# Up projections of two MLPs and of a SwiGLU feed-forward computed from un-normed x, with the norm's factor applied to the product

### What is the reference?

```python
# first block, layers 0 and 1 ("mlp0": latents and context, 512 tokens; "mlp1": latents, 256 tokens)
def modulate(h, shift, scale):
    return h * (1 + scale) + shift
def squared_relu_mlp(h, w1, w2):                      # D_FF = 4096
    return jnp.square(jax.nn.relu(h @ w1)) @ w2
x = x + g2 * squared_relu_mlp(modulate(rms_norm(x, norm_mlp[i]), sh2, sc2), mlp_w1[i], mlp_w2[i])

# second block ("ffn": latents, 256 tokens)
def modulate_2(t, gain, shift, scale):
    return rmsnorm(t, gain) * (1 + scale) + shift
def swiglu(h, w_ffn_in, w_ffn_out):                   # D_FF_2 = 2816
    a, b = split_cols(h @ w_ffn_in, (D_FF_2, D_FF_2))
    return (jax.nn.silu(a) * b) @ w_ffn_out
x = x + g2 * swiglu(modulate_2(x, norm2_g[layer], sh2, sc2), w_ffn_in[layer], w_ffn_out[layer])
```

### Which lines change?

For a group computed "early", TensorE multiplies the weights with the gain times x, without r, and carries two more columns, the shift vectors of the two sides (latents, context): width 258 instead of 256. VectorE then copies the column of the shift product to a small tensor and multiplies the bank by r; ScalarE applies relu or silu with that column as bias; in the MLPs VectorE squares, in the feed-forward it forms (b r + shift) times silu(a). The first MLP has only its first two groups made so, each as two products, one per side (latents, context), and the rest as before, its lead of three groups now starting at group 2; the second MLP has all 32 groups and the feed-forward all 44 made so, and these two no longer build `h_hi` and `h_lo`. The rounded early operands are made chunk by chunk during the residual add. The "ss" matmuls come after the first early product, the `ada_block`s beside these two norms after group 1, and `keep_busy` is no longer called around the three entries. The order in which VectorE and ScalarE serve groups and split weight parts is rewritten.

```diff
--- before.py
+++ after.py
...
-                "ffn": sq.rearrange("p a b -> p (a b)").rearrange("p (a b) -> p a b", b=LAT)}
-        relu["mlp1"] = arena[:, relu_at:relu_at + 3 * LAT].rearrange("p (a b) -> p a b", b=LAT)
+                "ffn": slab[:, FFN_RELU:FFN_RELU + 4 * LAT].rearrange("p (a b) -> p a b", b=LAT)}
...
+        EARLY = {"mlp0": 2, "mlp1": FF // P, "ffn": FF2 // P}
+        early_hi, early_lo = {}, {}
+        for name, sides, at in (("mlp0", SIDES, 12800), ("mlp1", 1, DC * TOK), ("ffn", 1, 0)):
+            assert at + 2 * sides * DC * EARLY_PITCH <= parts_at
+            early_hi[name] = split_tensor(f"{name}_early_hi", sides * DC, EARLY_PITCH, at=at)
+            early_lo[name] = split_tensor(f"{name}_early_lo", sides * DC, EARLY_PITCH, at=at + sides * DC * EARLY_PITCH)
...
+                first = start
+                if lead:
+                    made = [(m, part_of(m, 0, kc), open_group(tag(m))) for m in range(start, start + PARTS)]
+                    keep_busy(made[0][2], idle[0])
+                    ready = set()
+                    def lead_triple(k, m, q, b):
+                        if between:
+                            between(k, m)
+                        if q not in ready:
+                            ready.add(q)
+                            part_ready(q)
+                        return triple(b, q, 0, k, m)
+                    for k in range(stagger):
+                        for m, q, b in made[:-1]:
+                            lead_triple(k, m, q, b)
+                    for k in range(stagger):
+                        lead_triple(k, *made[-1])
+                    for k in range(stagger, kc - 2):
+                        for m, q, b in made:
+                            lead_triple(k, m, q, b)
+                    for m, q, b in made:
+                        lead_triple(kc - 2, m, q, b)
+                        close(lead_triple(kc - 1, m, q, b), tag(m))
+                    first = start + PARTS
...
+            def early(name, weights, groups, then=None):
+                sides, per = early_hi[name].shape[1] // DC, WEIGHTS[weights][1] // P
+                hi, lo = early_hi[name], early_lo[name]
+                for m in groups:
+                    mi = m % per
+                    if mi == 0:
+                        n, entry = len(stream), [weights, m // per, None]
+                        stream.append(entry)
+                    q = len(parts)
+                    parts.append([n, mi * DC * P, DC * P, (weights, m)])
+                    if mi == per - 1:
+                        entry[2] = len(parts)
+                    part_ready(q)
+                    for s in range(sides):
+                        t = early_tag(weights, m, s, sides)
+                        b = open_group(t)
+                        for k in range(DC):
+                            if m == 0:
+                                pe.wait_ge(*early_count("ready", name, k * sides + s + 1))
+                            wh, wl, c = w_hi[:, q % PARTS, k, :], w_lo[:, q % PARTS, k, :], s * DC + k
+                            mm(b[:, 0:LAT + 2], wh, hi[:, c, 0:LAT + 2], start=k == 0, stop=False)
+                            mm(b[:, 0:LAT + 2], wh, lo[:, c, 0:LAT + 2], start=False, stop=False)
+                            ins = mm(b[:, 0:LAT + 2], wl, hi[:, c, 0:LAT + 2], start=False, stop=k == DC - 1)
+                        close(ins, t)
+                        if m == 0 and s == 0:
+                            norm(name, sides * LAT, False)
+                    if then:
+                        then(m)
+                return n
...
-            def mlp(n, width, idle):
+            def mlp(n, width):
                 hi, lo = HID[f"mlp{n}"]
                 keep = HIDDEN_CHUNKS[f"mlp{n}"]
+                def fill_ada(m):
+                    if m == 1:
+                        ada_block()
                 def up(q):
+                    if n == 1:
+                        early("mlp1", "mlp_up1", range(8 * q, 8 * q + 8), fill_ada)
+                        return
+                    begun = early("mlp0", "mlp_up0", range(EARLY["mlp0"]), fill_ada) if q == 0 else None
                     split_linear(f"mlp_up{n}", [2 * q, 2 * q + 1], lambda k: h_hi[:, k, 0:width],
                                  lambda k: h_lo[:, k, 0:width], width, lambda m: (f"mlp_up{n}", 8 * q + m),
-                                 (lambda k, m: pe.wait_ge(sem(f"mlp{n}_h"), k + 1) if m == 0 else None) if q == 0
-                                 else None, lead=q == 0, idle=idle)
+                                 (lambda k, m: pe.wait_ge(sem(f"mlp{n}_h"), k + 1) if m == EARLY["mlp0"] else None)
+                                 if q == 0 else None, lead=q == 0, begun=begun,
+                                 start=EARLY["mlp0"] if q == 0 else 0, stagger=2)
...
-            norm("mlp0", TOK)
-            mlp(0, TOK, (13, 4))
+            mlp(0, TOK)
...
-            norm("mlp1", LAT, idle=4)
-            mlp(1, LAT, (8, 4))
+            mlp(1, LAT)
...
-            norm("ffn", LAT, False)
-            split_linear("ffn_in", range(11), lambda k: h_hi[:, k, 0:LAT], lambda k: h_lo[:, k, 0:LAT], LAT,
-                         lambda m: ("ffn_in", m), lambda k, m: pe.wait_ge(sem("ffn_h"), k + 1) if m == 0 else None,
-                         lead=True, idle=(8, 2))
+            early("ffn", "ffn_in", range(44))
...
+            def early_parts(name, n, width, c):
+                for s in range(width // LAT):
+                    A(early_hi[name][:, s * DC + c, 0:LAT], x[:, c, s * LAT:(s + 1) * LAT], ACT.Copy,
+                      scale=gains[n][:, 8 + c, s:s + 1]).then_inc(sem("early_hi"), 1)
...
+            def early_activation(name, tag, i, func, width):
+                sides = width // LAT
+                act.wait_ge(*early_count("raw", name, 2 * (i + 1) * sides))
+                for s in range(sides):
+                    t = early_tag(*tag, s, sides)
+                    a = relu[name][:, i % 3, s * LAT:(s + 1) * LAT]
+                    A(a, a, func, bias=stat[:, 0, 2 * i + s:2 * i + s + 1]).then_inc(free(t), 1)
+            def norm(name, width, chunk_ready, shift, presplit=0, late=0, behind=(), early=None):
                 A(warm[:, :], eps, ACT.Sqrt)
                 for c in range(DC):
-                    if c == 5 and presplit:
-                        split_until(split[0] + presplit)
+                    if c == 0 and early is not None:
+                        early_shift(name, early, width)
+                    if 2 <= c < 2 + presplit:
+                        split_until(split[0] + 1)
                     chunk_ready(act, c)
+                    if early is not None:
+                        early_parts(name, early, width, c)
...
+                    if name == "ffn" and step == "up":
+                        if i % 2 == 0 and i:
+                            high(i - 1)
+                        early_activation(name, tag, i, func, width)
+                        if i % 2:
+                            split_until(min(end, PART_END[tag] + PARTS + 2))
+                            high(i - 1)
+                        if i == total - 1:
+                            high(i)
+                        continue
                     if step_of:
                         step_of(j)
                     if step == "down":
                         continue
-                    filled(act, tag)
-                    if i >= 3:
-                        act.wait_ge(sem(f"{name}_hid"), i - 2)
-                    ins = A(relu[name][:, i % 3, 0:width], bank(tag)[:, 0:width], func)
-                    ins.then_inc(free(tag) if name == "ffn" else sem(f"{name}_relu"), 1)
-                    if name == "ffn":
-                        split_until(min(end, PART_END[tag] + PARTS + 1))
+                    if i < EARLY[name]:
+                        if i >= ahead:
+                            early_activation(name, tag, i, func, width)
+                    else:
+                        filled(act, tag)
+                        if i >= 3:
+                            act.wait_ge(sem(f"{name}_hid"), i - 2)
+                        A(relu[name][:, i % 3, 0:width], bank(tag)[:, 0:width], func).then_inc(sem(f"{name}_relu"), 1)
...
-            norm("mlp0", TOK, even_ready, None, late=1)
-            split_norm("mlp0", TOK, 0, 24)
-            mlp("mlp0", TOK, ACT.Relu, parts_before("mlp_down0"))
+            norm("mlp0", TOK, even_ready, None, early=0)
+            split_until(split[0] + 1)
+            early_activation("mlp0", ("mlp_up0", 0), 0, ACT.Relu, TOK)
+            def mlp0_step(c):
+                if c == 1:
+                    split_until(split[0] + 1)
+            split_norm("mlp0", TOK, 0, 24, mlp0_step)
+            split_until(split[0] + 1)
+            mlp("mlp0", TOK, ACT.Relu, parts_before("mlp_down0"), ahead=1)
...
-            norm("mlp1", LAT, lambda e, c: drained(e, ("odd_out", c)), None, PARTS)
```

(166 more changed lines are left out.)

73 lines of the change are left out of this document (47 added, 26 removed).

### What did one profiled run look like?

The page is one execution under the profiler, slowest core; times in us unless marked ns, Lnnn a source line. Parts: engine busy times, 40 slices in busy tenths (PEclk is TensorE's granted clock), DMA queues, the critical chain, the costliest instruction groups (busy, mean ns, idle before and its releaser), DMA issues.

```text
span 1709.0 us, 27926 instructions
## 1 busy us (share of the span) xinstructions
PE 1651.8 (97%) x11122; PEld 1323.1 (77%) x11122; DVE 936.4 (55%) x1683; ACT 704.9 (41%) x1293; POOL 193.4 (11%) x239
## 2 busy tenths in 40 slices
PE   5999999999999999989999999999999999999997
PEld 3775456788888888543578999988678899999997
DVE  5454654643434434255755676576568765555554
ACT  4433655331323233233553564445241465344443
POOL 0012442100000001016011000000024300200001
PEclk9999999999999999999999999999999999999999
DMA  9225991222222212433314454443221434435441
GB/s 403 107 99 236 393 357 50 99 99 99 99 99 96 93 67 97 160 151 123 148 48 184 162 198 169 178 157 143 99 99 52 149 149 181 165 148 197 167 170 60
DMA packets 21328, 254.10 MB, mean 149 GB/s; under 512 B 2256, under 2 KB 4560, under 8 KB 5584
## 3 DMA queue, kind: packets, MB, share of 16 engines
q1 hardware_dynamic: 18288, 244.60, 37.8%
q10 hardware_dynamic: 2912, 7.72, 1.3%
HBM read 251.26 MB, written 1.05 MB: 148 GB/s over the span
## 4 chain that ended last, share of the span: by engine, by line
PE 86%; DVE 6%; ACT 4%; issue 2%; DMA 2%; POOL 1%; SPq 0%; DVEq 0%; POOLq 0%; ACTq 0%
PE bank L582 18%; PE bank L584 18%; PE bank L583 18%; PE bank L534 11%; PE bank L653 4%; PE bank L732 3%; PE bank L1127 2%; PE bank L758 2%; PE bank L740 2%; DMA weights<-in_ada 2%; PE bank L1100 1%; DVE w_lo L1934 1%; ACT w_hi L1421 1%; PE bank L707 1%; PE bank L715 1%
## 5 line engine op out<-in xcount | busy, mean ns | idle before, releaser
L1421 ACT ACTIVATE w_hi<-weights 128x1024 fp32r<-128x1024 f32 (+2 forms) x282 | 285.3, 1013 | 241.2 <-PE bank L584 238.9
L1934 DVE TENSOR_TENSOR w_lo<-weights,w_hi 128x1024 fp32r<-128x1024 f32 (+2 forms) x282 | 327.5, 1169 | 73.0 <-ACT w_hi L1421 69.7
L582 PE MATMUL bank<-h_hi,w_hi 128*128 128x256 f32 (+1 forms) x1024 | 338.7, 331 | 9.0 <-DVE h_lo L1954 4.7
L584 PE MATMUL bank<-h_hi,w_lo 128*128 128x256 f32 (+1 forms) x1024 | 335.4, 328 | 0.0
L583 PE MATMUL bank<-h_lo,w_hi 128*128 128x256 f32 (+1 forms) x960 | 310.2, 323 | 0.0
L582 PEld LDWEIGHTS bank<-h_hi,w_hi 128*128 128x128 f32 x1024 | 192.8, 188 | 36.2 <-issue 13.1
L584 PEld LDWEIGHTS bank<-h_hi,w_lo 128*128 128x128 f32 x1024 | 192.8, 188 | 18.4
L583 PEld LDWEIGHTS bank<-h_lo,w_hi 128*128 128x128 f32 x960 | 180.8, 188 | 14.9
L582 PE MATMUL bank<-mlp_hidden_hi,w_hi 128*128 128x512 f32 (+1 forms) x512 | 173.5, 339 | 1.0 <-DVE w_lo L1934 0.9
L584 PE MATMUL bank<-mlp_hidden_hi,w_lo 128*128 128x512 f32 (+1 forms) x512 | 173.0, 338 | 0.0
L583 PE MATMUL bank<-mlp_hidden_lo,w_hi 128*128 128x512 f32 (+1 forms) x512 | 173.0, 338 | 0.0
(11 more groups left out here) (308 smaller groups left out, 2806.3 us busy)
## 6 DMA issues: line engine op xcount, KB each, us to landing
weights<-in_ada SPq DMA_DIRECT2D x36, 2048.0 KB, 9.6
weights<-in_mlp_up SPq DMA_DIRECT2D x16, 2048.0 KB, 7.6
weights<-in_mlp_down SPq DMA_DIRECT2D x16, 2048.0 KB, 7.7
weights<-in_ffn_in SPq DMA_DIRECT2D x11, 2048.0 KB, 7.6
weights<-in_in SPq DMA_DIRECT2D x8, 2048.0 KB, 7.5
weights<-in_gate SPq DMA_DIRECT2D x6, 2048.0 KB, 7.5
weights<-in_ffn_out SPq DMA_DIRECT2D x8, 1408.0 KB, 6.1
weights<-in_even_in SPq DMA_DIRECT2D x3, 2048.0 KB, 17.2
```

Source lines behind the costliest of these rows:

```text
L582: mm(out, wh, hi(k), start=k == 0, stop=False)
L584: return mm(out, wl, hi(k), start=False, stop=k == kc - 1)
L1421: A(split_part(w_hi, q), raw_part(q), ACT.Copy).then_inc(sem("w_hi_ready"), 1)
L1934: V.tensor_tensor(split_part(w_lo, q), raw_part(q), split_part(w_hi, q).bitcast(F32), ALU.subtract)\
```

### What were the times without the change?

| | before |
|---|---|
| time, median of 3 runs | 1712.06 us (1711.24 to 1715.61) |
| profiled execution: its own time, span | 1710.75 us, 1709.0 us |
| TensorE busy / weight loads | 1651.8 us (97%) / 1323.1 us (77%) |
| VectorE, ScalarE, GpSimd busy | 936.4 us (55%), 704.9 us (41%), 193.4 us (11%) |
| chain that ended last, share of the span | PE 86%, DVE 6%, ACT 4%, issue 2%, DMA 2% |
| mean granted clock of TensorE | 0.997 |
| VectorE in the second MLP: 128x256 product of a bank and SBUF (L1995); residual from a bank (L2009) | 0.425 us each; 0.484 us each |
| ScalarE, one weight part to `w_hi` (L1421) | 1.057 us |

### Faster or slower?

Run time went down by 1.6%.

The changed kernel takes 1684.9 us (1682.41 to 1686.75) against 1711.65 us for the kernel before; the ratio is 0.9841 with a 95% interval of 0.9817 to 0.9864, so 1.6% faster.

The account below looks back on a forecast made before the run. TensorE bounds the kernel on both sides of the three entries, a VectorE-to-scaled-chunk chain at them. 15 - 1.7 - 1 = 12.3 us off, said as 13.5 with the leads' small stalls gone: 1698.5 us, range 1692 to 1707 us.

Parts of the forecast that it names:

- Fill and wait before the first up matmul: Three entries: 7.5, 6.5 and 5.0 us of fill and wait, 19 us filled usefully; less 2, 1, 1 leaves 15.
- The step mis-sized: Old leads of three groups at the entries: their small stalls go too, moving the sum from 12.3 to 13.5 us off.
- The term with the wrong sign: Second MLP: VectorE's new work is off the chain if it fits; 1 us of stalls allowed as a loss.
- VectorE's work for a group: Second MLP: split 1.22, product, square and rest about 1.3, copy about 0.1: 2.6 us, or 3.0 with context norm's step.
- Two more columns: 1,824 matmuls of 258 columns instead of 256: 0.9 ns more each pro rata, 1.7 us lost in all.
- The rival: 258-column matmuls step by 10 ns more instead of 1, costing 18 us, ending near 1715 us; slower kernel 0.04.

### Why the forecast had the right direction and half the size

The main cause of the measured gain is the one forecast: TensorE no longer stops at the three norms. From the end of the product before a norm to the first matmul on hidden values (the second product of the feed-forward part) the changed kernel takes 8.1, 8.9 and 6.4 us less at the first MLP, the second MLP and the feed-forward, 23.4 of the 26.8 us; the 8.9 includes 1.2 us of the new split order. With the feed-forward alone put back its 6.4 us returned (133.24 us against 126.85), and with the second MLP alone put back, split order included, 9.3 us returned (58.74 against 49.48). What the forecast had wrong is the size: it left out most of a second stop behind each entry, and it counted VectorE's new order of work as a loss where it was a gain.

Point by point:

- **Fill and wait before the first up matmul, 19.0 us, less 4 us for new delays.** That this time was all waiting was right: with the constant matmuls taken out of the kernel before, the first up matmuls of the first MLP and the feed-forward started at the same distance from the sum (10.88 and 5.98 us, to the hundredth), those of the second MLP within 0.1 us (7.25 against 7.17). The 19.0 was 1 us too high. The closing sum at the first MLP takes 0.96 us (323.27 to 324.23) where the forecast had 0.5, and the ada block and the two sums at the second take 2.9 us where it had 2.4, so fill and wait were 7.1, 6.0 and 4.9 us, 18.0 in all. Of the 4 us taken off about 2 were lost: 18.0, the 6.4 of the next point and 1.2 of the new order make 25.6, and the entries gained 23.4. Part of the loss is a pause of 1.2 us for `w_lo` before the seventh group of the first MLP (358.86 to 360.04), where the matmuls otherwise step by 0.23.
- **The step mis-sized, 1.2 us for 6.4: the stop after the lead.** The old entry started three groups together (the lead). They ended close together (within 2.8 us at the first MLP and 1.4 us at the others), all three weight parts were in use until the first of them ended, and the fourth group had to wait for ScalarE and VectorE to split its part. In the kernel before this cost 2.24, 2.65 and 1.50 us at the three entries, 6.4 us. The forecast had only "small stalls of the old leads", 1.2 us. Eight of the constant matmuls stood in the first two of these gaps (four in the third) and hid most of each: the trace named only 0.35, 0.77 and 0.47 us as waits. With the constant matmuls out, it named 2.08, 2.47 and 1.35. In the first two VectorE began the split 1.9 and 1.2 us after ScalarE had `w_hi` done, because it served groups first; in the third it began at once.
- **The term with the wrong sign: the order of VectorE's work.** The forecast put 1 us of stalls against the second MLP, since VectorE has more to do there. That cost is real: with early groups and the old order the rest of that MLP took 142.68 us against 141.02 before, 1.7 us. But splitting the next weight part right after a group is served, ahead of the work that TensorE doesn't wait for, gave 4.8 us in the changed kernel, and 5.2 us when it was the only edit to the kernel before (1703.86 us, ratio 0.9967). With this order the added work costs the same: the rest of that MLP takes 137.13 us with the order alone and 139.07 in the changed kernel. The forecast added up VectorE's work for a group, 2.6 us or 3.0 beside TensorE's 2.84, and not the order in which it is done: in the third up block of the kernel before VectorE was busy for 74% (16.38 of 22 us), and its splits still started 3.19 and 2.99 us apart in turn.
- **Two more columns, 1.7 us.** Too high for this trace: a 258-column matmul steps by 0.1193 us (123.09 us over 1032), a 256-column one by 0.1189 (117.04 over 984), 0.6 us over all 1,824. In the kernel with the second MLP put back, the same feed-forward stretch stepped by 0.1211 with no wait on record, which I can't explain; it would be 2 ns a matmul and 4 us over all. The other two traces of this code have 0.1193. The Trainium skill, page "TensorE: Matmul & The Clock Gate", section "Back-to-back issue gap", puts the spacing of an isolated matmul at N/2.4 + 2.5 ns; an estimate from that is 0.8 ns for two columns, against 0.3 ns in this trace.
- **The product before the first MLP got 1.5 us shorter** (46.46 to 44.95), which the forecast had not seen: weight parts are split further ahead there as well, and a wait of 1.1 us for `w_lo` in it is gone. No run isolates the edit that does this.
- **The rival, 258 columns stepping by 10 ns more,** did not occur.

The terms add up: 18.0 - 2.2 + 6.4 + 4.8 - 1.7 + 1.5, and 0.6 at the feed-forward's second product, make 27.4 us (the 2.2 is the remainder at the entries and holds most of the 0.6 of the wider matmuls); the stretches have 27.5, and the rest of the kernel gives back 0.7. The 0.6 at the second product is not shown to come from the change: a kernel with the old feed-forward and only the split order of the second MLP moved took 63.44 us there as well. Without the new order in the second MLP the gain was 4.8 us smaller.

What stays open is how the 8.1 us at the first MLP split between its two early groups, the start of the lead at the third group and the new split order there; that entry was not put back by itself.

### What carries over to other kernels?

Constant matmuls that keep TensorE busy hide waits from the list of waits and from the busy share, so measure an entry from the end of the last useful matmul to the start of the next useful one, and look for a second gap where buffers that were filled together are released together. On an engine that works in order, here one busy for 74%, the pace of its consumer can be set by the distance between the operations that the consumer waits for: put them first after each hand-over, and leave the rest for later. When a norm's factor is one number per token, the product can go first and the factor after it; the price is vector work per group, here 40 us of VectorE off the chain.

### What did the runs show of the hardware that I had not expected?

- Taking the constant matmuls away cost 9 us (1718.68 us, ratio 1.0056) although they did nothing useful and delayed nothing. At the first MLP, after 6.95 us without a matmul, the granted clock was at 1.2 GHz, and 512-column matmuls stepped by 0.43 us instead of 0.23 until it was back at 2.4 GHz; the clock fell again in the stop after the lead, and the entry became 4.0 us longer. The other two lost 2.6 and 2.0 us after waits of 4.1 us. The early products do the same service as the fill with useful work: the granted clock stayed at 1.00 at the changed kernel's three entries (322 to 337, 906 to 916 and 1482 to 1490 us). The Trainium skill, page "TensorE: Matmul & The Clock Gate", section "What's actually happening", says that an idle array runs at 1.2 GHz and activity releases it; this trace agrees, with 0.43 us for 512 columns.
- VectorE's copy of one column of a bank, 128x1, took 0.157 us (mean of the 30 on record in the second MLP), over a third of the 0.415 us of the 128x256 product beside it.
- One and the same stretch of matmuls, with no wait on record and the granted clock at 1.00, took one of two times from trace to trace: the feed-forward's second product 64.04 or 64.05 us in three traces and 63.38 to 63.44 us in the four others, and which of them did not follow from the feed-forward's code. No run shows why, so a difference of 0.6 us in such a stretch says nothing of an edit.
